# Input halves, a batched narrow branch and row-paired 64-row matmuls in a two-layer hybrid block on one Trainium2 core

### What does this kernel compute?

```python
# layer 1
meta = broadcast(meta_tokens); h = concatenate([meta, x, zeros])      # 16 + 256 rows
h = rms_norm(x, norm_g)
proj = h @ w_in            # q_a, k_a, v_a, z_a, q_i (16 x 64), k_i (64), w_i (16), q_b, f_b, i_b, z_b, gates
qi = apply_partial_rope(q_i.reshape(B, T, H_IDX, D_IDX), *rope_i)
ki = apply_partial_rope(rms_norm(k_i, idx_k_norm_g)[:, :, None, :], *rope_i)[:, :, 0, :]
wi = w_i * (H_IDX ** -0.5 * D_IDX ** -0.5)
# per block of 128 queries
idx_logits = einsum('bqhd,bsd->bqhs', qib, ki32)
score = einsum('bqhs,bqh->bqs', relu(idx_logits), wib)
_, sel = top_k(where(admissible, score, -inf), topk)                  # then attention over sel
...
merged = sum(sigmoid(gates) * p);  x = x + merged @ w_out

# layer 2: the filter of its long convolution
h = sin(fr * (z @ w1 + b1)); h = sin(fr * (h @ w2 + b2)); h = sin(fr * (h @ w3 + b3))
h = h @ w4                                                            # 64 -> 2 x 1024
h_fwd = h[:, :HYENA_W] * decay;  h_bwd = h[:, HYENA_W:] * decay
```

### What does the change do?

- x arrives in two column halves in place of four quarters, and the rest of the first weight blocks is requested ahead of the second half. The meta rows have a semaphore of their own; their 16 transposes run as one batch at step 6, are scaled in one DVE operation and split by one ACT and one DVE operation. PE runs four warm-up matmuls at the start in place of two.
- The narrow branch holds its 16 meta rows as a third slot of the same tile, so the norm is one call over three groups and the rotation one call over three groups.
- The rotation of the indexer's queries is spread over two steps, and the indexer starts two steps later. In every second step it now runs two units, and their matmuls alternate between row half 0 to 63 (bank 6) and row half 64 to 127 (bank 7).
- The last product of the filter runs by column half, and its matmuls alternate between the two row halves likewise; the DVE operations behind it follow that order.

Semaphore and tile declarations, constant loads and some evictions are left out of the diff.

```diff
@@ -39,7 +39,7 @@
 ROT_A, ROT_I = HD // 4, DI // 4
 THETA_1, THETA_2 = 500000.0, 10000.0
 HB = 8
-N_FIRST, N_CONSTS = 3, 28
+N_FIRST, N_CONSTS = 2, 28
 LEVELS = 7
 
 C_QA, C_KA, C_VA, C_ZA, C_QI, C_KI = 0, 1024, 1536, 2048, 3072, 4096
...
@@ -150,10 +150,8 @@
         kam = at("kam", [META, KVA * HD], F32, d0 + 54 * KB)
         qi = at("qi", [P, NT, HI * DI], F32, d0 + 46 * KB)
         k0 = x1_at + 13 * KB
-        kiw = at("kiw", [P, NT, DI + HI], F32, k0)
-        kim = at("kim", [META, DI + HI], F32, k0 + 640)
-        ki2 = at("ki2", [P, NT, 2, DI], F32, k0 + 960)
-        ki2m = at("ki2m", [META, 2, DI], F32, k0 + 1984)
+        kiw = at("kiw", [P, NT + 1, DI + HI], F32, k0)
+        ki2 = at("ki2", [P, NT + 1, 2, DI], F32, k0 + 960)
         a0 = y0
         qt = at("qt", [P, HA, T], F32, a0)
         kt = at("kt", [P, KVA, TM], F32, a0 + 8 * KB)
...
@@ -412,17 +415,18 @@
         KEEP = 10
         LB_AT = 12
         VEC_AT = 8
+        META_AT = 6
         SQUARE_AT = [5, 7, 9]
         STAT_AT = 10
         KW_AT = 9
         KWT_AT = KW_AT + 4
         KI_AT = KWT_AT + 3
         KIT_AT = KI_AT + 4
-        QI_AT = [14, 8 * CHUNK_OF[C_QI + W] + KEEP + 1]
+        QI_AT = [13, 8 * CHUNK_OF[C_QI + W] + KEEP + 1]
         H_BANK = [2 + k % 6 for k in range(KT)]
-        IDX_AT = QI_AT[1] + 5
-
-        IDX_UNITS = [(0, list(range(e + 6 * u, min(e + 6 * u + 6, HI), 2))) for e in range(2) for u in range(3)] \
+        IDX_AT = QI_AT[1] + 7
+
+        IDX_UNITS = [(0, list(range(e + 6 * u, min(e + 6 * u + 6, HI), 2))) for u in range(3) for e in range(2)] \
             + [(1, [h]) for h in range(HI)]
         QA_AT = [8 * CHUNK_OF[C_QA + i * W] + KEEP + 2 for i in range(2)]
         QT_AT = [QA_AT[0] + 3, QA_AT[0] + 5, QA_AT[1] + 3, QA_AT[1] + 7]
@@ -501,7 +505,7 @@
         @block.sync
         def _(sp):
             def load_x(c):
-                cols = slice(c * W, (c + 1) * W)
+                cols = slice(c * BW, (c + 1) * BW)
                 for b in range(NT):
                     sp.dma_start(xt[:, b, cols], a["x"][0][b * P:(b + 1) * P, cols]).then_inc(x_in[c], 16)
 
@@ -525,11 +529,9 @@
             first_cols = slice(CHUNKS[0][0], CHUNKS[0][0] + W)
             load_x(0)
             sp.dma_start(raw[:, 0, 0:2, :], tile_rows(w_in, 0, 2 * P, first_cols)).then_inc(raw_first, 16)
+            sp.dma_start(raw[:, 0, 2:4, :], tile_rows(w_in, 2 * P, 2 * P, first_cols)).then_inc(raw_in[0], 16)
+            load_unit(0, 1, tile_rows(w_in, W, W, first_cols), first=True)
             load_x(1)
-            sp.dma_start(raw[:, 0, 2:4, :], tile_rows(w_in, 2 * P, 2 * P, first_cols)).then_inc(raw_in[0], 16)
-            load_x(2)
-            load_unit(0, 1, tile_rows(w_in, W, W, first_cols), first=True)
-            load_x(3)
             for s in (2, 3):
                 load_unit(0, s, tile_rows(w_in, s * W, W, first_cols), first=True)
             sp.dma_start(kw_raw[:, :, :], tile_rows(w_in, 0, D, slice(C_KI, C_KI + DI + HI))).then_inc(kw_in, 16)
...
@@ -667,7 +669,7 @@
         def _(act):
             act.dma_start(ident[:, :], a["c_ident"]).then_inc(first_in, 16)
             act.dma_start(stage_a[0:16, :], a["norm_g"].rearrange("o (k p) -> (o k) p", p=P)).then_inc(first_in, 16)
-            act.dma_start(xm[:, :], a["meta_tokens"]).then_inc(first_in, 16)
+            act.dma_start(xm[:, :], a["meta_tokens"]).then_inc(meta_in, 16)
 
             steps = [0]
 
...
@@ -895,6 +897,9 @@
                 if 2 <= g < KT // 2:
                     for k in (2 * g, 2 * g + 1):
                         keep_h_hi(k)
+                if g == META_AT + 2:
+                    act.wait_ge(meta_scaled, 1)
+                    act.activation(h_hi[:, :, 0:META], mg[:, :, :], ACT.Copy).then_inc(meta_hi_kept, 1)
                 if g == KW_AT - 2:
                     act.wait_ge(kw_in, 16)
                     act.activation(kw_hi[:, :, :], kw_raw[:, :, :], ACT.Copy).then_inc(kw_hi_kept, 1)
...
@@ -1232,14 +1238,15 @@
 
             dve.memset(junk[:, 0:W], 0.0).then_inc(warm_ready, 1)
             link(dve.memset(ones[:, :], 1.0))
+            link(dve.memset(kiw[:, NT, :], 0.0))
             dve.memset(ms[:, :], 0.0).then_inc(stats_clear, 1)
             dve.wait_ge(vec_turned, 1)
             dve.tensor_copy(vec_a[:, 0:KT], ps[2][:, 0:KT]).then_inc(vec_kept, 1)
             dve.wait_ge(vec_kept, 1)
             def keep_h_lo(k):
                 dve.wait_ge(h_hi_kept, k + 1)
-                dve.scalar_tensor_tensor(h_lo[:, k, :], ps[H_BANK[k]][:, 0:TM], vec_a[:, k:k + 1],
-                                         h_hi[:, k, :].bitcast(F32), ALU.mult, ALU.subtract).then_inc(h_lo_kept, 1)
+                dve.scalar_tensor_tensor(h_lo[:, k, META:TM], ps[H_BANK[k]][:, 0:T], vec_a[:, k:k + 1],
+                                         h_hi[:, k, META:TM].bitcast(F32), ALU.mult, ALU.subtract).then_inc(h_lo_kept, 1)
 
             for k in range(4):
                 keep_h_lo(k)
@@ -1292,30 +1299,29 @@
 
                 if g == KI_AT:
                     dve.wait_ge(kw_kept, 1)
-                    head_norm(kiw[:, :, 0:DI], P, 2, DI, g_i)
+                    head_norm(kiw[:, :, 0:DI], P, NT + 1, DI, g_i)
                 if g == KI_AT + 1:
-                    head_norm(kim[:, 0:DI].unsqueeze(1), META, 1, DI, g_i)
+                    half = ROT_I // 2
+                    tmp = [sq[:, i * 3 * half:(i + 1) * 3 * half].rearrange("p (g d) -> p g d", d=half)
+                           for i in range(4)]
+                    rotate(kiw[:, :, 0:half], kiw[:, :, half:2 * half], rope_i[:, :, 0, :], rope_i[:, :, 1, :], tmp)
                 if g == KI_AT + 2:
-                    for b in range(NT):
-                        rotate_heads(kiw[:, b:b + 1, 0:DI], P, 1, ROT_I // 2, rope_i[:, b])
-                    rotate_heads(kim[:, 0:DI].unsqueeze(1), META, 1, ROT_I // 2, rope_im)
                     for i in range(2):
                         dve.tensor_copy(ki2[:, :, i, :], kiw[:, :, 0:DI])
-                        dve.tensor_copy(ki2m[:, i, :], kim[:, 0:DI])
-
-                    dve.tensor_scalar(wi[:, :, :], kiw[:, :, DI:DI + HI], HI ** -0.5 * DI ** -0.5, None,
+
+                    dve.tensor_scalar(wi[:, :, :], kiw[:, 0:NT, DI:DI + HI], HI ** -0.5 * DI ** -0.5, None,
                                       ALU.mult).then_inc(ki_ready, 1)
                     dve.wait_ge(ki_ready, 1)
                 if g == KIT_AT + 2:
                     dve.wait_ge(ki_turned, 1)
                     dve.tensor_copy(kit[:, :], ps[2][:, 0:TM]).then_inc(ki_kept, 1)
                 for i in range(2):
-                    if g == QI_AT[i]:
-                        dve.wait_ge(chunk_kept, CHUNK_OF[C_QI + i * W] + 1)
-                        for b in range(NT):
+                    for b in range(NT):
+                        if g == QI_AT[i] + b:
+                            dve.wait_ge(chunk_kept, CHUNK_OF[C_QI + i * W] + 1)
                             rotate_heads(qi_h[:, b, 8 * i:8 * i + 8, :], P, 8, ROT_I // 2, rope_i[:, b],
                                          (qi_ready, NT * i + b + 1))
-                    if g == QI_AT[i] + 4:
+                    if g == QI_AT[i] + 5:
                         dve.wait_ge(qi_turned, i + 1)
                         for p in range(2):
                             x = 4 * i + 2 * p
@@ -1512,6 +1518,15 @@
                 if 2 <= g < KT // 2:
                     for k in (2 * g, 2 * g + 1):
                         keep_h_lo(k)
+                if g == META_AT + 2:
+                    dve.wait_ge(meta_turned, 1)
+                    dve.tensor_tensor(mg[:, :, :], ps[2][:, 0:KT * META].rearrange("p (k t) -> p k t", t=META),
+                                      vec_a[:, 0:KT].unsqueeze(2).broadcast_to([P, KT, META]),
+                                      ALU.mult).then_inc(meta_scaled, 1)
+                if g == META_AT + 3:
+                    dve.wait_ge(meta_hi_kept, 1)
+                    dve.tensor_tensor(h_lo[:, :, 0:META], mg[:, :, :], h_hi[:, :, 0:META].bitcast(F32),
+                                      ALU.subtract).then_inc(meta_lo_kept, 1)
                 if g == KW_AT - 2:
                     dve.wait_ge(kw_hi_kept, 1)
                     dve.tensor_tensor(kw_lo[:, :, :], kw_raw[:, :, :], kw_hi[:, :, :].bitcast(F32),
@@ -1611,24 +1626,24 @@
                         else:
                             dve.wait_ge(f_prod, i)
                         sine_args(ps[3 * i - 3][:, 0:P] if i else feat_sum[:, :], i)
-                for half in range(2):
-                    for c in range(2):
-                        if g == TAPS_AT[half] + 2 + c:
+                for c in range(2):
+                    for half in range(2):
+                        if g == TAPS_AT[c] + 2 + half:
 
                             dve.wait_ge(late_in, 16 * 4)
 
                             dve.wait_ge(turn_done, 8)
+                            dve.wait_ge(f_out, 4 * c + 4)
```

(91 more changed lines are left out.)

### Where does the old version spend its time?

How to read it: one execution, slowest core, us unless ns; L and a number is a source line. 1 busy time by engine, 2 the same in 40 slices (tenths; PEclk the granted TensorE clock), 3 DMA queues, 4 the chain that set the end, 5 groups by cost and what they waited for, 6 DMA issues and landing times.

```text
span 2340.1 us, 27592 instructions
## 1 busy us (share of the span) xinstructions
PE 2314.1 (99%) x10350; PEld 1822.4 (78%) x10350; DVE 1345.0 (57%) x1814; ACT 1008.9 (43%) x1325; POOL 400.7 (17%) x652
## 2 busy tenths in 40 slices
PE   9999999999999999999999999999999999999999
PEld 6766777678887877778877888888888888888887
DVE  4777555495967464566655654655444445444444
ACT  5434544324344433645533434445444444444443
POOL 3877887880000000000000000000000000000000
PEclk9999999999999999999999999999999999999999
DMA  8434555334446644554445555555556555555553
GB/s 260 154 116 130 172 174 163 118 118 144 162 134 208 234 164 142 169 164 157 159 134 171 173 183 198 185 180 184 194 169 193 193 180 181 191 183 180 193 184 126
DMA packets 183936, 398.94 MB, mean 170 GB/s; under 512 B 9720, under 2 KB 10995, under 8 KB 177809
## 3 DMA queue, kind: packets, MB, share of 16 engines
q1 hardware_dynamic: 178992, 386.56, 50.1%
q0 software_dynamic: 2784, 7.66, 1.3%
q10 hardware_dynamic: 2064, 3.42, 0.5%
HBM read 395.50 MB, written 2.10 MB: 170 GB/s over the span
## 4 chain that ended last, share of the span: by engine, by line
PE 95%; DVE 3%; ACT 1%; issue 1%; DMA 0%; ACTq 0%; DVEq 0%
PE ps L1901 29%; PE ps L1903 28%; PE ps L1902 28%; PE ps L2136 1%; DVE w_lo L1189 1%; PE ps L1932 1%; PE ps L2418 1%; PE ps L2404 1%; PE ps L2276 1%; PE ps L2028 1%; PE ps L2464 0%; PE ps L2070 0%; PE ps L2256 0%; PE ps L2344 0%; PE ps L2364 0%
## 5 line engine op out<-in xcount | busy, mean ns | idle before, releaser
L1189 DVE TENSOR_TENSOR w_lo<-raw,w_hi 128x1024 fp32r<-128x1024 f32 x720 | 883.3, 1237 | 731.0 <-ACT w_hi L688 726.5
L688 ACT ACTIVATE w_hi<-raw 128x1024 fp32r<-128x1024 f32 x720 | 751.2, 1057 | 726.2 <-PE ps L1903 718.7
L1901 PE MATMUL ps<-w_hi,h_hi 128*128 128x512 f32 x1696 | 684.9, 404 | 8.5 <-DVE w_lo L1189 7.6
L1903 PE MATMUL ps<-w_hi,h_lo 128*128 128x512 f32 x1696 | 669.9, 395 | 0.0
L1902 PE MATMUL ps<-w_lo,h_hi 128*128 128x512 f32 x1696 | 668.3, 394 | 0.0
L1901 PEld LDWEIGHTS ps<-w_hi,h_hi 128*128 128x128 f32 x1696 | 311.3, 184 | 94.7 <-issue 9.8
L1903 PEld LDWEIGHTS ps<-w_hi,h_lo 128*128 128x128 f32 x1696 | 310.8, 183 | 83.9
L1902 PEld LDWEIGHTS ps<-w_lo,h_hi 128*128 128x128 f32 x1696 | 311.5, 184 | 79.6 <-issue 1.4
L1901 PE MATMUL ps<-w_hi,x1t 128*128 128x512 f32 x672 | 273.1, 406 | 5.3 <-DVE w_lo L1189 5.3
L1902 PE MATMUL ps<-w_lo,x1t 128*128 128x512 f32 x672 | 266.1, 396 | 0.0
L1903 PE MATMUL ps<-w_hi,x1t 128*128 128x512 f32 x672 | 265.9, 396 | 0.0
(11 more groups left out here) (434 smaller groups left out, 1995.7 us busy)
## 6 DMA issues: line engine op xcount, KB each, us to landing
raw<-w_in SPq DMA_DIRECT2D x163, 1024.0 KB, 5.2
raw<-w_ffn_gate SPq DMA_DIRECT2D x44, 1024.0 KB, 5.2
raw<-w_ffn_up SPq DMA_DIRECT2D x44, 1024.0 KB, 5.2
raw<-w_ffn_down SPq DMA_DIRECT2D x44, 1024.0 KB, 4.8
raw<-w_out SPq DMA_DIRECT2D x32, 1024.0 KB, 5.1
raw<-w_branch SPq DMA_DIRECT2D x16, 1024.0 KB, 5.1
raw<-w_br_hyena SPq DMA_DIRECT2D x8, 1024.0 KB, 5.0
raw<-w_br_attn SPq DMA_DIRECT2D x8, 1024.0 KB, 5.1
```

The source lines that it names most:

```text
L688: act.activation(w_hi[:, h % 4, :, 0:width], raw[:, h // 2, 2 * (h % 2):2 * (h % 2) + 2, 0:width], ACT.Copy).then_inc(split_hi, 1)
L1189: dve.tensor_tensor(w_lo[:, h % 4, :, 0:width], raw[:, h // 2, 2 * (h % 2):2 * (h % 2) + 2, 0:width], w_hi[:, h % 4, :, 0:width].bitcast(F ...
L1901: pe.matmul(dst, hi, w_h, start=first, stop=False)
L1903: return pe.matmul(dst, lo, w_h, start=False, stop=last)
```

### What were the times without the change?

| | before |
|---|---|
| median of 3 runs | 2342.12 us (2340.96 to 2344.11) |
| profiled execution, its own time | 2341.8 us |
| span of the profile | 2340.1 us |
| PE busy, share of the span | 2314.1 us, 99% |
| PEld | 1822.4 us, 78% |
| DVE | 1345.0 us, 57% |
| ACT | 1008.9 us, 43% |
| POOL | 400.7 us, 17% |
| mean granted PE clock, share of full speed | 0.995 |
| moved by DMA | 398.94 MB, mean 170 GB/s |

### What did the forecast say?

The prediction took PE, busy for 99% of the span, to bound the kernel. Its terms, 4 + 1 + 7 + 3.7 + 1 - 3, about 14 us, gave 2328 us, between 2321 and 2337 us, faster with a chance of 0.90.

### What happened to the run time?

New time over old: 0.9907, so faster.

The changed kernel takes 2321.44 us (median of 4 runs, 2318.09 to 2322.79) where the kernel before takes 2342.09 us (4 runs). The ratio is 0.9907, with a 95% interval of 0.9894 to 0.9919. The profiled execution took 2322.62 us, with a span of 2320.6 us, 19.5 us shorter than the span before.

The account below looks back on a forecast made before the run.

Parts of the forecast that it names:

- The start, counted as 1 us: Start of the kernel: the wait for the meta rows goes, less a larger first half of x and two warm-ups; 1 us gained.
- the wait of 2.8 us for the meta rows: At the start, PE's wait of 2.8 us for the meta rows goes; part of a term counted as 1 us.
- the larger first load: At the start, the first half of x is twice as large; set against the gain there, leaving 1 us.
- The warm-ups that the prediction charged for: At the start, two more warm-up matmuls run on PE; set against the gain there, leaving 1 us.
- 4 us of wait: Narrow branch: PE's 4.3 us wait for a low weight part behind small-tile norm and rotation on DVE; 4 us taken away.
- 1 us of slow restart: Narrow branch: PE comes back slow, its next matmul 0.79 us against 0.50 us after another wait; 1 us taken away.
- The indexer was counted as 7 us: Indexer: 64 matmul records, estimated at 14 us in all; half goes, 7 us, if the row halves work at the same time.
- 3 us that DVE takes back: Around the normalisation of the queries on DVE: a PE faster through the indexer waits longer than its 2.67 us; 3 us given back.
- The assumption that the two row halves work at the same time: Indexer matmuls: both row halves run at once, which no run had shown yet; if so, 7 us gained.
- The filter was counted as 3.7 us: Last product of the filter: it takes 3.70 us twice, and half of that goes, 3.7 us.
- The way to a slower kernel, 2352 us: Row halves do not overlap, scores pile onto DVE, larger first load holds first product: 15 us waits, 5 us gained; slower 0.04.
- The pile-up on DVE behind the norm of the queries: Condition of the 2352 us case: the later indexer piles its scores onto DVE's norm of queries and keys.

### Why was the prediction right in direction and too small in size?

The forecast was 2328 us, 14 us less than before, with a range of 2321 to 2337 us. Measured were 2321.44 us; by the ratio of 0.9907 to 2342.1 us it is 2320.3 us, a gain of 21 to 22 us and just outside the low end of the range. The main cause of the measured outcome is PE time and PE waits taken out of the first 250 us and of the filter: 6.15 us at the start, 6.4 us in the narrow branch, 4.2 us net in the indexer and 3.4 us in the filter, by the start of the same step of the weight stream in the two traces. All but 0.6 us of it stays to the end, where the spans differ by 19.5 us, since PE is busy for 99% of the span. The piece that was misjudged most lies at the start, where the timeline of the kernel before shows small transposes of the meta rows between two steps of the weight stream:

```profile
18.29 0.23 PE L1982 MATMUL ps<-ident,xm 16*128 16x16 f32 x1
18.45 0.44 PE L1984 MATMUL ps<-ident,xt 128*128 128x128 f32 x2
18.82 0.23 PE L1982 MATMUL ps<-ident,xm 16*128 16x16 f32 x1
18.98 0.44 PE L1984 MATMUL ps<-ident,xt 128*128 128x128 f32 x2
19.17 0.48 PE L1901 MATMUL ps<-w_hi,h_hi 128*128 128x512 f32 x1
```

- **The start, counted as 1 us, gave 6.15 us. This is the term that failed, and it makes up 5 of the 6 us by which the sum was short of the 19.5 us between the spans.** The prediction looked at the wait of 2.8 us for the meta rows and set the larger first load and the warm-ups against it. It left out the small transposes of the meta rows, four ahead of the first product and 12 between the weight steps. In the lines above a 16-row transpose, two 128-row ones, and the same again take 0.88 us up to the next product, where the changed kernel needs 0.36 us for four 128-row ones (15.13 to 15.49 us). With those 12, and the wider evictions that belong to them, put back alone the kernel took 2325.29 us, its span was 3.5 us longer, and each of six steps was 0.64 us longer. All 16 in one batch take 1.11 us (34.48 to 35.59 us). The Trainium skill, TensorEngine Tiling (Array Packing), Key Properties, states that a change of the tiling mode drains TensorE; the trace agrees in that the same small transpose takes 0.07 us in a batch and 0.16 us, with slower large ones behind it, when the two kinds take turns.
- **The wait for the meta rows was worth less than its 2.8 us and the slow restart behind it suggested.** Up to the second step the start had gained 3.68 us. With that wait and two warm-ups put back the second step came 1.76 us later, and the time, 2321.58 us, shows no difference. Another 0.64 us are the small transposes behind the first step. The rest, about 1.2 us, are by the traces the four meta transposes ahead of the first product, which no run put back alone: the transposes there took 2.98 us before (8.64 to 11.62 us) and 1.76 us (8.92 to 10.68 us) in the run with the wait, both slower than the 0.92 us (7.88 to 8.80 us) of the changed kernel. The warm-ups that the prediction charged for cost nothing and brought nothing: with two in place of four the kernel took 2320.13 us, since the first product waits for the low weight part in either case. What the halves of x and the order of the first loads are worth by themselves was not tried.
- **The narrow branch was counted as 4 us of wait and 1 us of slow restart; it gave 6.4 us.** The mechanism was right: with its operations separate again the wait was back with 4.08 us, PE came back at a granted clock of 0.50, and the kernel took 2327.11 us. Before, DVE took 3.3 us for the norm of two blocks of 128 rows (71.29 to 74.61 us) and 3.1 us for that of the 16 meta rows (76.01 to 79.07 us); with all three as groups of one call it takes 3.8 us (65.04 to 68.84 us).
- **The indexer was counted as 7 us, less 3 us that DVE takes back; the stretch gave 4.2 us, and that this is so near to 4 is in part luck.** The assumption that the two row halves work at the same time was right: with pairs of units within the same row half, twelve records took 1.73 us in place of 1.00 us, and the stretch of the indexer (steps 24 to 48 of the weight stream) took 4.3 us longer. The Trainium skill, TensorE: Matmul & The Clock Gate, Part 3 on packing small matmuls, states that matmuls on different row groups run concurrently; this trace agrees, 12 records in the time of six. But two units in one visit also halve the number of visits between the products, which the prediction did not count: by the starts of the products each of the 11 visits saved is worth 0.28 us, an estimate of 3 us. The part given back was larger than 3 us as well: in this stretch PE now waits 1.87, 3.30, 0.37 and 1.05 us for low weight parts, where it waited 2.67 us, and the granted clock is 0.50 for 6.8 us (115.2 to 122.0 us), where it was so for 3.4 us (131.9 to 135.3 us).
- **The filter was counted as 3.7 us and gave 3.4 us**: 3.70 us became 1.99 us, twice. Issuing one row half after the other took the same 2.00 us.
- **The way to a slower kernel, 2352 us, did not come.** Of its three conditions, row halves that do not overlap was false, and so was a first product held by the larger first load: it started 2.43 us earlier. The pile-up on DVE behind the norm of the queries was real, 5.2 us of wait against 2.7 us.

### What carries over to other kernels?

On an engine that bounds the kernel, look between the large instructions as well as at its waits: here two small transposes that took turns with large ones lengthened a step by 0.64 us, and 16 of them in one batch took 1.11 us. Matmuls of 64 rows are best put where both row halves have work in the same visit, and in few visits; the order within a visit mattered little here (2320.14 us with one half after the other). A DVE norm for 16 rows took nearly as long as one for two blocks of 128 rows (3.1 against 3.3 us), so slots of one tile beat separate tiles, above all where the low part of the next weight stands behind them.

### What did the runs show of the hardware that was not expected?

The same wait does not always cost the same clock. In the changed kernel PE came back from 3.30 us of wait at 116.52 us and the granted clock of the stretch was 0.77; in the run with two warm-ups in which PE waits for the meta rows at the start, and which is the same kernel here, it came back from 3.29 us at 118.15 us, and the clock stayed at 1.00. Both lines are of the windows view (the stretch, its length, busy time and records of PE, PEld, DVE, ACT and POOL, the clock, the DMA share and GB/s), first of the changed kernel:

```profile
108.00:123.00 15.00, 9.82 (x40) 6.96 (x37) 13.37 (x25) 3.21 (x5) 13.42 (x21) 0.77 0.39 126
```

and then of the run that waits for the meta rows:

```profile
108.00:123.00 15.00, 9.99 (x54) 7.27 (x54) 14.55 (x32) 4.03 (x6) 13.32 (x22) 1.00 0.28 84
```

From step 24 to step 32 of the weight stream the changed kernel takes 33.7 us and the other run 31.1 us, with waits that differ by 0.2 us in all. These 2.6 us are as much as some of the edits, and the runs of the changed kernel lie up to 4.7 us apart; so a change of 1.8 us at the start can be read from the trace and not from the medians. What decides it stays open.

With the row halves issued one after the other, the second half began early: the starts of the first twelve records fall into two series of six, and the second begins with the third record of the first.

```
row half issued first:   101.002 101.230 101.351 101.475 101.597 101.720
row half issued second:  101.358 101.585 101.707 101.830 101.952 102.075
```

The trace does not name the row half of a record; the split into series is read from the spacing of 0.12 us that records of one half keep. The semaphores of the trace bear it out: the last matmul of each half raises one, and the records that do so are those that start at 101.720 and 102.075 us, the ninth and the twelfth; in the order of issue they would be the sixth and the twelfth. The Trainium skill, TensorE: Matmul & The Clock Gate, Part 3, The mechanism, states that matmuls start and end in program order; here the second half overtakes the last three records of the first, and the measurement decides.
